# The MLP's weight panels: high parts on ScalarE in place of GpSimd

### Which function is being tuned?

```python
a = jnp.square(jax.nn.relu(rms_norm(h, g_mlp[l]) @ w_up[l]))   # 1024 x 4096
h = h + a @ w_down[l]
```

### What was edited?

A function `take_mlp_panel` has ScalarE wait for a panel's place and its data and write the high part. It stands in ScalarE's program before the relu of eight of the up pieces of each group (panels 2 to 9 of the group), after the up pieces (panels 10 to 17, of which 16 and 17 are the first two of the next group), and in the last group among the squares of the norm that follows (panels 10 to 15). GpSimd's loop over these 62 panels skips its high part and waits for ScalarE's (`taken`). The helpers that are called stand as before:

```diff
@@ -236,6 +236,12 @@
 
             pool.wait_ge(S("weight_free"), 2 * two + (UNIT_MAIN + x + CREDIT))
             split_panel(pool, 2 * two + (UNIT_MAIN + x), x, two + UNIT_MAIN, x, taken)
+
+        def take_mlp_panel(act, g, p):
+
+            act.wait_ge(S("weight_free"), 16 * g + (UNIT_MAIN + 40 + p + CREDIT))
+            out, src = panel_high(act, p % 2, 8 * g + (UNIT_MAIN + 20 + p // 2), p % 2)
+            high(act, out, src).then_inc(S("w_high"), 1)
 
         def take_panel(act, n):
 
@@ -1081,8 +1087,13 @@
                 for n, part in after.get(q, ()):
                     norm_pe(pe, n, part)
 
+
+        MLP_TAKEN = {3: 2, 4: 3, 6: 4, 8: 5, 10: 6, 12: 7, 14: 8, 16: 9}
+
         def mlp_act(act, g):
             for q in range(17):
+                if q in MLP_TAKEN:
+                    take_mlp_panel(act, g, MLP_TAKEN[q])
                 if q < 16:
                     act.wait_ge(S("mlp_mm"), 32 * g + q + 1)
                     if q >= 4:
@@ -1093,6 +1104,8 @@
                     cols = slice(h * HALF, (h + 1) * HALF)
                     act.wait_ge(S("hid_ready"), 16 * g + q)
                     high(act, y_r[:, c, cols], hid[:, c, cols]).then_inc(S("hid_high"), 1)
+            for p in () if isinstance(g, int) and g == 3 else range(10, 18):
+                take_mlp_panel(act, g, p)
 
         def mlp_dve(dve, g):
             for q in range(17):
@@ -2547,9 +2560,15 @@
             with loop(pool, 8) as i:
                 for x in range(2):
                     split_later_panel(pool, i + 4, x, True)
-            with loop(pool, (LATER - 8) // 2 - 12) as i:
+            with loop(pool, 9) as i:
                 for x in range(2):
                     split_later_panel(pool, i + 12, x)
+            with loop(pool, 31) as i:
+                for x in range(2):
+                    split_later_panel(pool, i + 21, x, True)
+            with loop(pool, (LATER - 8) // 2 - 52) as i:
+                for x in range(2):
+                    split_later_panel(pool, i + 52, x)
             split_later_panel(pool, (LATER - 8) // 2, 0)
             rw_pool(pool, 0)
             split_later_panel(pool, (LATER - 8) // 2, 1)
@@ -2698,6 +2717,8 @@
                 split_act(act, "u2", h, in_(uT[:, :, PAD:]), in_h, lambda k: [norm_out("fin", k, h)], ks, shift=lambda k: ada[:, k:k + 1])
 
             for q in range(15):
+                if q % 2 == 1 and q < 12:
+                    take_mlp_panel(act, 3, 10 + q // 2)
                 fin_square(q)
             norm_root(act, "fin", 0, f_rs)
             act.wait_ge(S("ada_ready"), 1)
```

### Where does the old version spend its time?

How to read it: one execution, slowest core, us unless ns; L and a number is a source line. 1 busy time by engine, 2 the same in 40 slices (tenths; PEclk the granted TensorE clock), 3 DMA queues, 4 the chain that set the end, 5 groups by cost and what they waited for, 6 DMA issues and landing times.

```text
span 2543.9 us, 35110 instructions
## 1 busy us (share of the span) xinstructions
PE 2385.8 (94%) x14660; PEld 1809.5 (71%) x14660; DVE 1252.5 (49%) x1481; ACT 789.7 (31%) x1409; POOL 726.3 (29%) x328
## 2 busy tenths in 40 slices
PE   7999989999898898899999999999989999999997
PEld 4767665555377776677788788787867677778875
DVE  5766644443651622447315215125552846467554
ACT  4333435555722322213002002002232522254321
POOL 2312111110134521233334334434433123223222
PEclk9999999999999999999999999999999999999998
DMA  3111101011212210011111111111221001100022
GB/s 141 58 42 50 34 25 50 34 34 37 104 42 90 84 33 17 25 50 35 49 50 45 47 42 58 41 50 50 91 78 49 26 26 34 44 25 12 4 100 75
DMA packets 36507, 126.05 MB, mean 50 GB/s; under 512 B 3856, under 2 KB 4368, under 8 KB 35984
## 3 DMA queue, kind: packets, MB, share of 16 engines
q1 hardware_dynamic: 30096, 103.30, 12.8%
q10 hardware_dynamic: 6272, 20.72, 2.1%
HBM read 114.57 MB, written 8.91 MB: 49 GB/s over the span
## 4 chain that ended last, share of the span: by engine, by line
PE 85%; DVE 9%; ACT 4%; issue 1%; POOL 1%; ACTq 0%; DVEq 0%; POOLq 0%
PE PS L179 21%; PE PS L181 21%; PE PS L180 20%; PE PS L1751 2%; PE PS L800 2%; PE PS L785 2%; PE PS L640 1%; PE PS L997 1%; PE PS L663 1%; PE PS L812 1%; DVE y_r L189 1%; POOL w_lo L189 1%; PE PS L825 1%; PE PS L974 1%; PE PS L642 1%
## 5 line engine op out<-in xcount | busy, mean ns | idle before, releaser
L226 POOL TENSOR_TENSOR w_hi<-w_raw,const 128x1024 fp32r<-128x1024 f32 x144 | 282.9, 1965 | 1644.8 <-PE PS L179 1482.7
L179 PE MATMUL PS<-u_r,w_hi 128*128 128x512 f32 x1280 | 521.3, 407 | 22.2 <-DVE arena_r L189 6.9
L181 PE MATMUL PS<-u_r,w_lo 128*128 128x512 f32 x1280 | 507.7, 397 | 0.0
L180 PE MATMUL PS<-arena_r,w_hi 128*128 128x512 f32 (+1 forms) x1152 | 440.3, 382 | 0.0
L189 POOL TENSOR_TENSOR w_lo<-w_raw,w_hi 128x1024 fp32r<-128x1024 f32 x160 | 414.0, 2588 | 55.3 <-ACT w_hi L185 44.0
L179 PEld LDWEIGHTS PS<-u_r,w_hi 128*128 128x128 f32 x1280 | 242.1, 189 | 97.0 <-issue 11.4
L181 PEld LDWEIGHTS PS<-u_r,w_lo 128*128 128x128 f32 x1280 | 242.2, 189 | 57.2
L180 PEld LDWEIGHTS PS<-arena_r,w_hi 128*128 128x128 f32 x1152 | 218.8, 190 | 44.7 <-issue 0.7
L179 PE MATMUL PS<-h_r,w_hi 128*128 128x512 f32 x512 | 211.3, 413 | 10.1 <-DVE u_r L377 9.8
L179 PE MATMUL PS<-y_r,w_hi 128*128 128x512 f32 x512 | 202.9, 396 | 3.0 <-DVE arena_r L189 3.0
L181 PE MATMUL PS<-h_r,w_lo 128*128 128x512 f32 x512 | 203.0, 397 | 0.0
(11 more groups left out here) (389 smaller groups left out, 3705.5 us busy)
## 6 DMA issues: line engine op xcount, KB each, us to landing
w_raw<-in_w SPq DMA_DIRECT2D x184, 512.0 KB, 3.5
h<-in_xT ACTq DMA_DIRECT2D x1, 4096.0 KB, 13.4
u<-parked_stream ACTq DMA_DIRECT2D x1, 4096.0 KB, 13.0
out<-arena SPq DMA_DIRECT2D x16, 256.0 KB, 2.0
parked_stream<-h ACTq DMA_DIRECT2D x6, 512.0 KB, 2.6
h<-in_xT SPq DMA_DIRECT2D x8, 256.0 KB, 7.4
h<-in_xT ACTq DMA_DIRECT2D x8, 256.0 KB, 9.2
const<-in_const ACTq DMA_DIRECT2D x1, 1408.0 KB, 14.7
```

The lines of the kernel that those rows point to most:

```text
L179: first = pe.matmul(out, a[0], b[0], start=start, stop=False)
L180: pe.matmul(out, a[0], b[1], start=False, stop=False)
L181: return first, pe.matmul(out, a[1], b[0], start=False, stop=stop)
L226: pool.tensor_tensor(out, src, cst("ones")[:, 0:1].broadcast_to([P, D]), ALU.mult).then_inc(S("w_high"), 1)
```

### What were the times without the change?

| | |
|---|---|
| median of 3 runs | 2548.68 us |
| the profiled execution | 2545.8 us, its span 2543.9 us |
| PE (TensorE) busy | 2385.8 us, 94% |
| DVE (VectorE) busy | 1252.5 us, 49% |
| ACT (ScalarE) busy | 789.7 us, 31% |
| POOL (GpSimd) busy | 726.3 us, 29% |
| share of the chain of waits that ended last | PE 85%, DVE 9%, ACT 4%, POOL 1% |
| the MLP's groups | 178.5 us from the same subtraction in one group to the next (1416.90 to 1595.43 us in the chain) |

### Did it help?

About level: a run takes 0.23% less time than it did.

The kernel after takes 2542.14 us (median of 13 runs) against 2548.68 us before; the ratio is 0.9977, with a 95% interval of 0.9969 to 0.9986, which is 3.6 to 7.9 us faster.

The account below looks back on a forecast made before the run. TensorE was taken to set the MLP's time, almost never waiting. Four turns of 0.7 to 0.8 us, about 3 us off 2548.7, gave 2546.0 us, a little short of the full sum for panel 2's tightness; range 2543.4 to 2548.9 us.

Parts of the forecast that it names:

- TensorE waits for VectorE at the four turns: At each turn from up to down half, TensorE's 0.7 us wait ends with VectorE's subtraction; the change would remove it.
- making them faster is worth nothing by itself: In the MLP, weight panels already come in time, so faster panels alone were claimed to gain nothing.
- the rest of the removed GpSimd work lies beside a busy TensorE: Away from the MLP's turns, the other 120 us of GpSimd work removed was claimed to lie beside a busy TensorE.
- four times 0.7 to 0.8 us: Idle time of TensorE saved at the four up-to-down turns, summed to about 3 us of 2548.7.
- the rival that the prediction named: Panel 2 of each group late through ScalarE's order: about 1 us overrun, eight times, near 2553.5 us; slower by over 0.2%: 0.07.

### Why was the prediction too small?

The prediction was 2546.0 us, a gain of about 3 us, with a range down to 2543.4; 2542.14 us were measured, a gain of 0.23%.

The MLP runs in four groups, each an up half and a down half of eight weight panels, 384 matmuls a half; "the turn" is the step from an up half to its down half. The main cause of the outcome lies at the four turns. One panel's split on GpSimd no longer holds up VectorE there, so four stops of TensorE go, 4.1 us, and TensorE then runs all four down halves at a faster pace, 4.2 us, for which one up panel of a group has to be ready earlier as well: 628.73 to 620.44 us from the first down half to the second block.

**What held.** The prediction said that TensorE waits for VectorE at the four turns because GpSimd starts to split a weight panel just then, which slows VectorE's square (2.10 us) and subtraction (about 2.8 us), and that the wait would go. It went at all four: both VectorE operations take 0.69 us after the change. In the kernel before, GpSimd's high part ended at 1416.36 us and the square at 1416.91, 0.55 us behind it, so most of the square's own 0.69 us came after GpSimd was done; the subtraction ran beside GpSimd's low part in the same way. The Trainium skill, "SBUF — State Buffer", section "Who interferes with whom", says that a VectorE instruction with two SBUF inputs contends with a GpSimd instruction that reads SBUF, and that the ports which the two share are an exclusive lock; the trace agrees for the square. With no work moved at all, and GpSimd only made to hold that one panel until VectorE was done, the wait went too (625.46 us from the first down half to the second block, 628.73 before). That the remaining 58 panels move off GpSimd for nothing held only as long as the wait at the turn stood: with the panel at the turn left on GpSimd, and all others on ScalarE, the kernel took 1.0004 of the time before.

**The step that failed** is "making them faster is worth nothing by itself", said of the weight panels because they already came in time, with its companion that the rest of the removed GpSimd work lies beside a busy TensorE. The prediction counted the idle time alone, four times 0.7 to 0.8 us, and took the matmuls' pace as given. But the pace of the down halves changed: TensorE starts a matmul each 0.2289 us in all four after the change, where before it was 0.2311 us behind the stop in three of them and 0.2333 us in the first. Over 384 matmuls a half that is 4.2 us, beside 4.1 us for the four stops themselves (1.0 to 1.1 us each, with the restart, and not 0.7 to 0.8); 8.3 us in all, of which the whole kernel shows 3.6 to 7.9 us.

Four runs show what changes this pace. With the whole change in place, a wait of 0.34 us put back at the turn lengthened each half by 1.5 us: the matmuls went on at 0.2311 us behind it, and the whole kernel could not be told from the kernel before (ratio 1.0003, 0.9993 to 1.0012). With the panel at the turn alone on ScalarE there was no wait, and the first down half ran at 0.2289 us but the other three at 0.2333: 625.46 us for the stretch, so 5.0 of the 8.3 us were lost (ratio 0.9988). With that panel only held back on GpSimd, the stretch took the same 625.46 us. With one more panel in each of the last three groups on ScalarE, the third up panel, whose place is freed only one piece (half a panel, 24 matmuls) ahead of its use, all four halves ran at 0.2289 us, and 7 panels in place of 62 gave the whole gain (620.43 us, ratio 0.9970).

The 3 us of the prediction come near the 3.3 us that the stretch gains when the waits alone go, but by luck: the four stops are worth 4.1 us and the first half gains in pace, and the other three lose pace against the kernel before.

**The step that went the wrong way** is the rival that the prediction named: that the third up panel is the tightest, about half a microsecond from a wait because ScalarE comes to it late, for which the predicted time was put a little higher. The panel comes earlier than before: it is ready 0.80 us ahead of its first matmul after the change, and 0.28 us where GpSimd makes its high part. The prediction added up ScalarE's path and did not add up GpSimd's for comparison: 1.9 us of high part and 2.7 us of low part, the latter 2.39 us where VectorE does not run beside it. At 0.28 us TensorE never shows a wait, but the weight load of that matmul comes 18 ns later, the matmuls behind it are up to 22 ns out of step, and the next down half runs at another pace.

**What stays open.** That the late weight load is what puts the matmuls out of step is read from the order in time, and how 22 ns in an up half lead to another pace in the next down half is not shown: why one entry gives 0.2289 us and another 0.2333 is not known. An early third panel alone does not do it, as after a stop at the turn the next down half was entered at 0.2333 us with the panel ready 0.8 us ahead, too. The first down half was entered at 0.2333 us in two kernels in which nothing near it explains it. One execution of each kernel was profiled; how often each pace comes in the others wasn't seen, though the two kernels with all four halves at 0.2289 us also have the two lowest ratios.

### What carries over to other kernels?

Where TensorE is busy all the time, a wait costs its idle time and may also set the pace of all the matmuls behind it: compare the time per matmul in like stretches before and after, not the waits alone. Look at how long ahead of its use an operand is ready even where no wait is shown; here, once the stops were gone, half a microsecond more at 3 panels was worth 5 us of the traced stretch, and 55 of the 62 moved panels were worth nothing that could be measured. When two engines block each other, try first to shift one of them in time; the one panel of each group that mattered for the wait needed no other engine.

### What did the runs show of the hardware that was not expected?

In the MLP a product of three matmuls (128x128 by 128x512, each with its own weight load) takes 687, 693 or 700 ns on average at a granted clock of 1.00, and a down half of 128 products keeps to one of these until a stop, or until the norm's matmuls come between in the fourth half; they lie 6.7 ns apart. Single products scatter by some nanoseconds, most around 693. The up halves always took 693 on average. TensorE's starts repeat to 1 ns over hundreds of matmuls between executions of different kernels, so a difference of 20 ns in one place can be followed through a trace.
